# A two-layer hybrid decoder trunk: retention's rotary swap moved from TensorE to VectorE, and its values produced token-major over four PSUM banks

## What was changed

The product with perm_ret, its copies by ScalarE and its steps in the schedule go. VectorE now reads the projection from PSUM: one product with the cosine, four products of 32 partitions each with the sine that write to the partitions of the other half, and one addition. They run as the post-processing of the items rq and rk. The four rv items no longer hold one head each but two of the eight tiles of the width with all 512 value columns; the normed input is the stationary operand, the weights move, and four banks hold 128 tokens each until the fourth item is done. ScalarE copies them straight to the place that the weighted values read; the transposes and the copies ahead of them go.

```diff
@@ schedule
         if h + 1 < MLA_HEADS:
             s.append(("mla_qk", h + 1))
-        else:
-            s.append(("ret_rope", "rq", 0))
...
-    rest = [("rk", 0), ("rk", 1)] + [("rv", h) for h in range(RET_HEADS)]
-    after = [("ret_rope", "rq", 1), ("ret_rope", "rk", 0), ("ret_rope", "rk", 1)] + [("ret_v", h) for h in range(RET_HEADS)]
-    for it, t in zip(rest, after):
+    for it in [("rk", 0), ("rk", 1)] + [("rv", j) for j in range(CH)]:
         item(*it)
         if it == ("rk", 0):
             s.append(("mla_pv", MLA_HEADS - 1))
-        s.append(t)
...
+RV_BANK = ("s1", "w0", "misc", "o")
@@ TensorE
+                def retention_values(j):
+
+                    i = ITEM_AT[("rv", j)]
+                    pe.wait_ge(w_lo_ready, e.at(w_lo_ready, i + 1))
+                    _, w_h, w_l = weights(layer, i)
+                    for k in range(DT // CH * j, DT // CH * (j + 1)):
+                        a = k % (DT // CH) * CH * P
+                        wh, wl = w_h[:, a:a + CH * P], w_l[:, a:a + CH * P]
+                        for t in range(CH):
+                            dst = take(("rv", t)) if k == 0 else bank[e.bank_of(("rv", t))]
+                            r = slice(t * P, (t + 1) * P)
+                            nc.tensor.matmul(dst[:], h_hi[:, k, r], wh, start=(k == 0), stop=False)
+                            nc.tensor.matmul(dst[:], h_hi[:, k, r], wl, start=False, stop=False)
+                            last = nc.tensor.matmul(dst[:], h_lo[:, k, r], wh, start=False, stop=(k == DT - 1))
+                            if k == DT - 1:
+                                done(last, ("rv", t))
+                    if j < CH - 1:
+                        last.then_inc(rv_read, 1)
...
-                def swap_halves(key, perm, src, rows):
-                    dst = take(key)
-                    done(nc.tensor.matmul(dst[0:rows, :], perm[0:rows, 0:rows], src, start=True, stop=True), key)
@@ ScalarE
-                    elif kind in ("rq", "rk"):
+                    elif kind == "rq" and j == 0:
                         act.wait_ge(full[e.bank_of((it, 0))], e.use(full, (it, 0)))
...
-                        copy_out((it, 0), (ret_q if kind == "rq" else ret_k)[:, j, :], src)
-                    elif kind == "rv":
-                        if j >= 2:
-
-                            act.wait_ge(full[e.bank_of(("ret_v", j - 2))], e.use(full, ("ret_v", j - 2)))
-                        copy_out((it, 0), ret_vt[j % 2][:])
+                        act.dma_start(ret_decay[:], decay).then_inc(decay_in, 16)
+                    elif kind == "rv" and j == CH - 1:
+                        for t in range(CH):
+                            copy_out(("rv", t), ret_v[:, :, t, :], bank[RV_BANK[t]][:].rearrange("p (a b) -> p a b", b=P))
...
-                    elif kind == "ret_v":
-                        copy_out(s, ret_v[:, s[1], :, :].rearrange("p a b -> p (a b)"))
@@ VectorE
-                def rope(key, src, cos, sin, dst, sig):
-
-                    r, swapped = src
+                def ret_rope(key, dst):
+
                     dve.wait_ge(full[e.bank_of(key)], e.use(full, key))
                     ps = bank[e.bank_of(key)]
-                    V.tensor_tensor(t1[swapped, :], r, cos[swapped, :], ALU.mult).then_inc(dve_link, 1)
-                    dve.wait_ge(dve_link, e.made(dve_link))
-                    V.tensor_tensor(t2[swapped, :], ps[swapped, :], sin[swapped, :], ALU.mult).then_inc(free[e.bank_of(key)], 1)
+                    half = RET_DK // 2
+                    V.tensor_tensor(t1[:], ps[:], cos_ret[:], ALU.mult)
+                    for a in range(0, P, half):
+                        first = a % RET_DK == 0
+                        b = slice(a + half, a + RET_DK) if first else slice(a - half, a)
+                        last = V.scalar_tensor_tensor(t2[a:a + half, :], ps[b, :], -1.0 if first else 1.0, sin_ret[b, :],
+                                                      ALU.mult, ALU.mult)
+                    last.then_inc(free[e.bank_of(key)], 1)
                     dve.wait_ge(free[e.bank_of(key)], e.use(free, key))
-                    V.tensor_tensor(dst, t1[swapped, :], t2[swapped, :], ALU.add).then_inc(sig, 1)
-                    dve.wait_ge(sig, e.made(sig))
+                    V.tensor_tensor(dst, t1[:], t2[:], ALU.add).then_inc(ret_qk_ready, 1)
+                    dve.wait_ge(ret_qk_ready, e.made(ret_qk_ready))
...
+                    elif kind in ("rq", "rk"):
+                        if layer == 0:
+                            dve.wait_ge(tables_in, 16 * 2 * (2 * P // RET_DK))
+                        ret_rope((it, 0), (ret_q if kind == "rq" else ret_k)[:, j, :])
```

More of the change, by code:

```diff
@@ L54 @@
 TABLE_SET = "natural_log_exp_and_others"
-LINKS = {"act": 104, "dve": 56}
+LINKS = {"act": 104, "dve": 52}
 LEVELS = (64, 32, 16, 8, 4)
@@ L87, in tiles_of @@
         return [(CQT, P, 0, P), (CKT, P, CQT * P, P)]
+    if kind == "rv":
+        return [(DT // CH, CH * P, 0, CH * P)]
     return [(DT, P, 0, P)]
@@ L196, in build_schedule @@
         item(*mb[3 * h])
-        if h == 0:
-            s.append(after[-1])
         s += [("ret_s", h, 2), ("ret_s", h, 3)]
@@ L242, in build_uses @@
             use("misc", ("ssq",))
+        elif kind == "item" and s[1] == "rv":
+            if s[2] == 0:
+                for t, b in enumerate(RV_BANK):
+                    use(b, ("rv", t))
         elif kind == "item" and layer == 0 and s[1:] in BATCH:
@@ L255, in build_uses @@
             use("o", (kind, s[1]))
-        elif kind in ("hg_out", "ret_out", "cq_norm", "ckv_norm", "ret_rope", "ret_v"):
+        elif kind in ("hg_out", "ret_out", "cq_norm", "ckv_norm"):
             use("misc", s)
@@ L351 @@
 for _n, _s in (("ones", P), ("inv", 1), ("quarter", 1), ("quarter_pi", 1), ("eps", 1), ("one", 1), ("c", DT),
-               ("ident", P), ("perm_ret", P), ("m64", P), ("m32", P), ("m16", P),
+               ("ident", P), ("m64", P), ("m32", P), ("m16", P),
                ("m8", P), ("m4", P), ("mbase", P), ("reset", SEQ), ("neg", P), ("final_g", DT)):
@@ L378 @@
     "cq_sq": CQT + CKT, "cq_sum": CQT + CKT, "cqn_t": CQT + CKT, "cqn_hi": CQT + CKT, "cqn_ready": CQT + CKT,
-    "q_ready": MLA_HEADS, "k_ready": MLA_HEADS, "p_max": CH * MLA_HEADS, "ret_qk_ready": 4,
+    "q_ready": MLA_HEADS, "k_ready": MLA_HEADS, "p_max": CH * MLA_HEADS, "ret_qk_ready": 4, "rv_read": CH - 1,
     "act_link": LINKS["act"], "dve_link": LINKS["dve"] - (MOD_SECTIONS - MOD_USED[layer]) // 2,
@@ L490, in build @@
         yc_hi, yc_lo = at("yc_hi", 64 * KB, [P, CH, SEQ], F32R), at("yc_lo", 72 * KB, [P, CH, SEQ], F32R)
-        ret_vt = (at("ret_vt0", 80 * KB, [P, SEQ]), at("ret_vt1", 88 * KB, [P, SEQ]))
         ret_g = at("ret_g", 82 * KB, [P, SEQ])
@@ L560, in build @@
         q_ready, k_ready, p_max = (signal(n) for n in ("q_ready", "k_ready", "p_max"))
-        ret_qk_ready, decay_in = signal("ret_qk_ready"), signal("decay_in")
+        ret_qk_ready, decay_in, rv_read = signal("ret_qk_ready"), signal("decay_in"), signal("rv_read")
         mg_t, mg_hi_ready, mg_ready = (signal(n) for n in ("mg_t", "mg_hi_ready", "mg_ready"))
@@ L811, in _ @@
                             first_items()
+                        elif s[1] == "rv":
+                            retention_values(s[2])
                         elif ITEM_AT[s[1:]] > 1:
@@ L855, in _ @@
                         column_sums(s, (sq_sum if kind == "cq_norm" else ckv_sum)[:])
-                    elif kind == "ret_rope":
-                        pe.wait_ge(free[e.bank_of((s[1:], 0))], e.use(free, (s[1:], 0)))
-                        swap_halves(s, c("perm_ret"), (ret_q if s[1] == "rq" else ret_k)[:, s[2], :], P)
-                    elif kind == "ret_v":
-                        pe.wait_ge(free[e.bank_of((("rv", s[1]), 0))], e.use(free, (("rv", s[1]), 0)))
-                        transposes(s, lambda k: ret_vt[s[1] % 2][:, k * P:(k + 1) * P])
                     elif kind == "mla_qk":
@@ L903, in _ @@
                         pe.wait_ge(free[e.bank_of(("ret_s", h, 3))], e.use(free, ("ret_s", h, 3)))
-                        pe.wait_ge(free[e.bank_of(("ret_v", h))], e.use(free, ("ret_v", h)))
+                        pe.wait_ge(free[RV_BANK[-1]], e.use(free, ("rv", CH - 1)))
                         weighted_values(s, lambda k: ret_v[:, h, k, :], ret_sc)
@@ L949, in split @@
                             it = ITEMS[RING_ITEMS[r - RING][1]]
-                            before = (it, len(tiles_of(it)) - 1)
-                            act.wait_ge(full[e.bank_of(before)], e.use(full, before))
+                            if it[0] == "rv" and it[1] < CH - 1:
+                                act.wait_ge(rv_read, e.at(rv_read, it[1] + 1))
+                            else:
+                                before = ("rv", CH - 1) if it[0] == "rv" else (it, len(tiles_of(it)) - 1)
+                                act.wait_ge(full[e.bank_of(before)], e.use(full, before))
```

(19 more changed lines are left out.)

## The computation

```python
def apply_rope(x, cos, sin):
    half = x.shape[-1] // 2
    x1, x2 = x[..., :half], x[..., half:]
    return jnp.concatenate([x1 * cos - x2 * sin, x2 * cos + x1 * sin], axis=-1)

def retention_mixer(q_raw, k_raw, v_raw, cos, sin):      # 4 heads, RET_DK = 64, RET_DV = 128
    q = apply_rope(q_raw..., cos[:, None], sin[:, None])
    k = apply_rope(k_raw..., cos[:, None], sin[:, None]) * (DK ** -0.5)
    v = v_raw...
    # decayed causal product of q and k, times v
...
for l in range(DEPTH):
    h = rmsnorm(x, norm_g[l]) * (1.0 + scale) + shift
    (a_q, a_f, a_i, a_g, b_cq, b_ckv, b_kr, b_g,
     c_q, c_k, c_v, c_g, m_a, m_b, m_c) = split_cols(h @ w_in[l])
    y_c = retention_mixer(c_q, c_k, c_v, cos_r, sin_r) * silu(c_g)
    ...
```

## Baseline

| | |
|---|---|
| time, median of 3 runs | 1353.59 us (1353.09 to 1354.54) |
| the profiled execution: its own time, its span | 1356.47 us, 1354.7 us |
| TensorE busy (matmul) | 1308.1 us, 97% of the span |
| VectorE busy | 678.0 us, 50% |
| ScalarE busy | 645.9 us, 48% |
| GpSimd busy | 724.1 us, 53% |
| chain that ended last | PE 91%, DVE 4%, ACT 3%, POOL 1% |
| mean granted TensorE clock | 0.983 |

### Its profile

One profiled execution on the slowest core, in us unless ns is written; L12 is line 12 of the kernel. 1 busy time (PEld: TensorE's weight loads), 2 busy tenths in 40 slices (PEclk: granted clock), 3 DMA queues, 4 the chain that ended last, 5 costly groups with the idle time before them and its releaser, 6 DMA issues.

```text
span 1354.7 us, 17300 instructions
## 1 busy us (share of the span) xinstructions
PE 1308.1 (97%) x5938; PEld 1036.3 (77%) x5938; DVE 678.0 (50%) x1111; ACT 645.9 (48%) x995; POOL 724.1 (53%) x1495
## 2 busy tenths in 40 slices
PE   5999999999999999999979999999999999999996
PEld 2878887787777777788857888778777777778884
DVE  6766776434564344353355677642355423433333
ACT  3366655434554244354335566554455434444431
POOL 3365456674334554576647555576433454556662
PEclk7999999999999999999989999999999999999998
DMA  9321223342223333242222211233211222232221
GB/s 368 120 85 63 70 72 93 132 133 90 82 83 105 114 98 117 89 136 94 94 70 94 78 63 63 71 111 123 86 62 63 83 89 86 78 102 86 93 94 63
DMA packets 40792, 131.89 MB, mean 97 GB/s; under 512 B 5248, under 2 KB 5376, under 8 KB 39424
## 3 DMA queue, kind: packets, MB, share of 16 engines
q1 hardware_dynamic: 30336, 111.57, 24.3%
q10 hardware_dynamic: 10368, 19.21, 4.8%
HBM read 128.13 MB, written 2.10 MB: 96 GB/s over the span
## 4 chain that ended last, share of the span: by engine, by line
PE 91%; DVE 4%; ACT 3%; POOL 1%; issue 1%; DMA 1%; ACTq 0%; DVEq 0%
PE ps_st L774 23%; PE ps_st L776 23%; PE ps_st L775 23%; PE ps_o L796 5%; PE ps_s L827 3%; PE ps_s L874 2%; PE ps_s L898 2%; PE ps_w L883 1%; PE ps_misc L791 1%; POOL w_lo L646 1%; PE ps_misc L782 1%; PE ps_w L729 1%; DMA cur<-params_cur 1%; PE ps_s L829 1%; PE ps_misc L787 1%
## 5 line engine op out<-in xcount | busy, mean ns | idle before, releaser
L646 POOL TENSOR_TENSOR w_lo<-raw,w_hi 128x128 fp32r<-128x128 f32 x1472 | 711.6, 522 | 589.9 <-ACT w_hi L952 589.7
L774 PE MATMUL ps_st<-h_hi,w_hi 128*128 128x512 f32 x984 | 401.0, 407 | 2.5 <-POOL w_lo L646 2.0
L776 PE MATMUL ps_st<-h_hi,w_lo 128*128 128x512 f32 x984 | 384.2, 390 | 0.0
L775 PE MATMUL ps_st<-h_lo,w_hi 128*128 128x512 f32 x984 | 383.5, 390 | 0.0
L774 PEld LDWEIGHTS ps_st<-h_hi,w_hi 128*128 128x128 f32 x984 | 185.2, 188 | 47.4 <-issue 6.8
L775 PEld LDWEIGHTS ps_st<-h_lo,w_hi 128*128 128x128 f32 x984 | 185.3, 188 | 42.0 <-issue 6.2
L776 PEld LDWEIGHTS ps_st<-h_hi,w_lo 128*128 128x128 f32 x984 | 184.9, 188 | 39.8
L952 ACT ACTIVATE w_hi<-raw 128x1024 fp32r<-128x1024 f32 x184 | 193.3, 1051 | 27.9 <-PE ps_st L776 24.7
L974 ACT ACTIVATE gate_t<-gate_x 128x512 f32<-128x512 f32 x80 | 50.5, 631 | 247.6 <-DVE gate_x L1273 247.5
L1273 DVE TENSOR_SCALAR gate_x<-ps_st 128x512 f32<-128x512 f32 x79 | 54.5, 690 | 220.3 <-PE ps_st L776 219.9
L976 ACT ACTIVATE gate_t<-gate_t,cs 128x512 f32<-128x512 f32 x80 | 57.9, 724 | 2.6
(11 more groups left out here) (283 smaller groups left out, 2003.8 us busy)
## 6 DMA issues: line engine op xcount, KB each, us to landing
raw<-w_stream SPq DMA_DIRECT2D x184, 512.0 KB, 3.4
mod_w<-w_mod ACTq DMA_DIRECT2D x64, 256.0 KB, 2.7
pro_w<-w_mod_first SPq DMA_DIRECT2D x8, 1024.0 KB, 14.0
x<-x_t SPq DMA_DIRECT2D x4, 512.0 KB, 7.4
ret_decay<-decay ACTq DMA_DIRECT2D x2, 1024.0 KB, 4.7
out_t<-o_t SPq DMA_DIRECT2D x8, 256.0 KB, 2.1
raw_extra<-w_stream SPq DMA_DIRECT2D x2, 512.0 KB, 20.1
cs<-cst SPq DMA_DIRECT2D x1, 836.0 KB, 7.5
```

Of the source, the lines that this page charges most:

```text
L646: ins = nc.gpsimd.tensor_tensor(lo[:, r], whole[:, r], hi[:, r].bitcast(F32), ALU.subtract)
L774: nc.tensor.matmul(dst[0:m, :], wh, hi, start=(k == 0), stop=False)
L775: nc.tensor.matmul(dst[0:m, :], wh, lo, start=False, stop=False)
L776: last = nc.tensor.matmul(dst[0:m, :], wl, hi, start=False, stop=(k == nk - 1))
```

## On the chip

The edit cost 0.52% of the run time.

| | before | after |
|---|---|---|
| time, median of 17 runs | 1353.85 us (1352.71 to 1359.87) | 1360.98 us (1360.13 to 1366.54) |
| the profiled execution: own time, span | 1356.47 us, 1354.7 us | 1360.45 us, 1358.7 us |
| TensorE busy | 1308.1 us | 1301.2 us |
| VectorE busy | 678.0 us | 694.9 us |
| mean granted TensorE clock | 0.983 | 0.981 |

The ratio of the times is 1.0052, with a 95% interval from 1.0037 to 1.0066: the change made the kernel slower, by about 7 us. The two profiled executions lie only 4.0 us apart in span. The execution profiled before took 1356.47 us, 2.6 us above its kernel's median, and it reached the MLA heads of layer 0 about 1.7 us later than the one after did.

The account below looks back on a forecast made before the run. TensorE, busy for 97% of the span, was taken to set the end. Stalls less saving, 2 x 3.8 + 3.6 - 10.4 = +0.8 us, plus 5.7 us of clock gave 1360.1 us; taking most of that, 1359 us, range 1352 to 1364.

Parts of the forecast that it names:

- The saving: On TensorE, per layer: four permutation products (3.44 us) and sixteen transposes (1.76 us) go, 5.2 us, so 10.4 us in all.
- The value products: On TensorE: they keep number and width, 96 of 512 columns per layer, and only change banks; nothing expected.
- The stalls: TensorE waits behind VectorE's rotations: about 3.8 us per layer at head 6's weighted values, 3.6 us at head 7's transposes, layer 0.
- The clock: Slow TensorE clock after each of three stalls: about 1.9 us each, 5.7 us on top, 1360.1 us; most of it taken.
- The way to the other side: VectorE's shifted operations shorter or behind the copy, stalls under 1.5 us, clock up: about 1348 us; faster by over 0.2%: 0.14.

## Review

### Why the prediction was right, and where it was mis-sized

**The main cause.** The kernel became 7 us slower because VectorE rotates a query tile in six operations (4.2 us) ahead of a small operation that TensorE waits for. In both layers a copy of 0.42 us, of the transposed weights that head 6's weighted values read, stands behind the first rotation. In layer 0 an addition of 0.16 us, which frees the bank for head 7's transposes, stands behind the second. With the two rotations put behind these operations on VectorE, and nothing else altered, the changed kernel took 1344.71 us in place of 1360.98 us, which is 0.9920 of the time before (0.9898 to 0.9941).

**The saving (forecast 10.4 us): held.** The forecast took away four permutation products at 0.86 us and sixteen transposes at 0.11 us per layer. With the stalls gone, the stage from head 7's first scores to retention's first scores was 4.9 us shorter than before in each layer (47.72 against 52.63 us, and 46.30 against 51.22 us), and 0.44 us of transposes per layer went behind it: 2 x (4.9 + 0.44) = 10.7 us. The medians show a little less, 9.1 us (1353.85 to 1344.71 us).

**The value products (forecast: nothing): held.** They run at 0.23 us each over four banks as they did over one. With the value part of the change alone, and the rotations left as they were, the kernel took 1350.23 us, 0.9971 of the time before. That is 3.6 us less between the medians, about the 3.5 us of the transposes that went.

**The stalls (forecast 3.8 us in each layer and 3.6 us more in layer 0): held.** The trace after has 3.79 us ahead of head 6's weighted values in both layers. It has 3.91 us ahead of head 7's transposes in layer 0, where 0.45 us was there before, so 3.46 us more; together 11.0 us. (The forecast's own figures, VectorE done at 420.1 us and TensorE ready at 416.19 us, give 3.9 us rather than the 3.8 us it wrote.) What made the forecast possible was the order of VectorE's own list: an item's post-processing runs ahead of the mixer steps that follow it, so work that moves from a mixer step into the item's post-processing moves up in the queue. The four operations of 32 partitions took 2.79 us, 0.70 us each, as much as an operation of 128 partitions. The Trainium skill, "VectorE: DVE Perf Modes", section "Two Vector instructions with no wait between them", says that an instruction whose input or output starts in another group of 32 partitions than the last one in the same memory starts only when all earlier ones have finished. The trace agrees as far as it goes, with four operations on four such groups at about 0.70 us each, end to end; no run here varied the groups to test it.

**The clock (forecast 5.7 us if all three stalls bring a slow stretch): right in its mechanism, discounted too far.** The prediction worked out 1.9 us for each of three stalls, 1360.1 us in sum, and then took only most of it for its single figure of 1359 us. All three stalls brought a stretch at a granted clock below 1.00, and with idle products put on TensorE during the stalls the clock stayed at 1.00, the kernel took 1354.21 us, and the stages of the two layers were 3.94 and 1.66 us shorter: 5.6 us, 1.9 us for each stall. So the mis-sized term is the discount of 1.1 us. The remaining 0.9 us between 1360.1 and the measured 1360.98 us is within the noise: the interval of the ratio, 1.0037 to 1.0066, is 1358.9 to 1362.8 us. There was some luck in the size of the price. It was read from a stretch behind a wait of 4.28 us at the layer boundary (the one that ended at 700.02 us), and the price behind waits of 3.8 us came out the same. The Trainium skill, "TensorE: Matmul & The Clock Gate", section "What's actually happening", gives TensorE's clock two states, 1.2 and 2.4 GHz; the trace agrees, with products of 0.43 us behind the stall where they took 0.23 us.

**The way to the other side (about 1348 us if the shifted operations were shorter or slipped behind the copy): it did not happen by itself.** The operations were not shorter. When the rotations were put behind the small operations by hand, the time was 1344.71 us, lower than that sketch because no stall was left of these three but the 0.4 us that was there before.

The balance by stages: stalls and slow clock together cost 11.4 + 5.7 = 17.0 us (the change against the same change with late rotations, summed before rounding), of which 5.6 us are the clock's. The saving is 10.7 us, and 17.0 - 10.7 = 6.3 us stands against 7.1 us between the medians.

### What to carry to other kernels

When work moves off the engine that sets the end, look at the queue that it moves into: what stands behind the new place, and does the busy engine wait for it? Here 4.2 us on an engine that is busy half of the time were enough to turn a saving of 10.7 us into a loss of 7 us, and the same work a few places later in that queue kept the saving. Price a stall of a few us on TensorE with the slow stretch that may follow it, and not only with its own length.

### What the runs showed of the hardware

- Each of the three stalls of 3.8 to 3.9 us on TensorE was followed by a stretch with a granted clock below 1.00 (0.74 in 420 to 424 us, 0.61 in 436 to 440 us, 0.68 in 1076 to 1080 us); it cost 1.7 us after the one stall of layer 1, and 3.9 us after the two of layer 0. With idle products of 3.65 us inside the stall the clock stayed at 1.00. It also stayed at 1.00 behind the wait of 0.80 us that came up with only the first rotation put later.
- The last addition of a rotation, which reads two operands from SBUF, took 0.69 us in half of the places and up to 1.77 us in the others, with the same shape. The changed kernel and the three that rotate as it does show 32 of them around the query and key tiles. All 12 with GpSimd idle took 0.69 us. Of the 20 that overlapped a run of GpSimd's subtractions, 4 took 0.69 us and 16 took 0.70 to 1.77 us. That GpSimd delayed it is not shown.
